# Order of an expert's gate and up products on TensorE: interleaved by contraction tile, or one after the other

**Trace summary.** How to read it: one execution, slowest core, us unless ns; L and a number is a source line. 1 busy time by engine, 2 the same in 40 slices (tenths; PEclk the granted TensorE clock), 3 DMA queues, 4 the chain that set the end, 5 groups by cost and what they waited for, 6 DMA issues and landing times.

```text
span 2588.3 us, 32566 instructions
## 1 busy us (share of the span) xinstructions
PE 2186.5 (84%) x13188; PEld 1505.8 (58%) x13188; DVE 895.9 (35%) x1311; ACT 686.6 (27%) x999; POOL 37.2 (1%) x57
## 2 busy tenths in 40 slices
PE   7898778778788997777778698979999899888998
PEld 6776433223257864333223486655997776656987
DVE  4533100000034432000000363445674554354663
ACT  4332111111143321111111351132443441132443
POOL 0000000000000000000000000000000000000000
PEclk9999888888888997987888799979999899979999
DMA  7144699999981446999999830044551510045540
GB/s 285 49 167 173 282 429 427 429 429 428 427 305 66 163 162 251 429 429 429 429 428 428 327 110 0 0 163 130 165 184 52 212 66 0 1 163 164 186 164 17
DMA packets 136785, 591.95 MB, mean 229 GB/s; under 512 B 5584, under 2 KB 54816, under 8 KB 112112
## 3 DMA queue, kind: packets, MB, share of 16 engines
q1 hardware_dynamic: 135584, 586.89, 57.3%
q0 software_dynamic: 1104, 3.70, 0.4%
HBM read 589.51 MB, written 1.05 MB: 228 GB/s over the span
## 4 chain that ended last, share of the span: by engine, by line
issue 46%; PE 28%; DMA 21%; DVE 2%; POOL 1%; ACT 1%; SPq 1%; DVEq 0%; POOLq 0%; ACTq 0%
DMA ring<-in_w_up 18%; PE ps L536 14%; PE ps L1001 9%; DMA ring<-in_w_down 3%; PE ps L1017 1%; PE ps L1027 1%; POOL stat L627 1%; PE ps L991 1%; PE ps L973 0%; PE ps L955 0%; SPq L699 0%; DVE ring_lo L512 0%; ACT slab_hi L507 0%; DMA pos_i<-in_positions 0%; PE ps L553 0%
## 5 line engine op out<-in xcount | busy, mean ns | idle before, releaser
L1001 PE MATMUL ps<-ring,area 128*32 128x512 f32 x1984 | 326.1, 735 | 102.8 <-DMA ring<-in_w_up 84.0
L512 DVE TENSOR_TENSOR ring_lo<-ring,slab_hi 128x2048 fp32r<-128x2048 f32 x128 | 292.9, 2291 | 292.6 <-ACT slab_hi L507 289.0
L507 ACT ACTIVATE slab_hi<-ring 128x2048 fp32r<-128x2048 f32 x128 | 243.2, 1909 | 325.6 <-PE ps L536 308.0
L1001 PEld LDWEIGHTS ps<-ring,area 128*32 128x32 f32 x1984 | 79.9, 130 | 314.7 <-issue 185.6
L536 PE MATMUL ps<-hT_hi,slab_hi 128*128 128x256 f32 x832 | 239.5, 288 | 9.8 <-DVE hT_lo L529 9.8
L536 PE MATMUL ps<-hT_lo,slab_hi 128*128 128x256 f32 x832 | 238.7, 287 | 0.0
L536 PE MATMUL ps<-hT_hi,ring_lo 128*128 128x256 f32 x832 | 238.6, 287 | 0.0
L1167 ACT ACTIVATE area<-ps 128x512 f32<-128x512 f32 x32 | 19.1, 597 | 654.5 <-PE ps L1001 654.5
L1017 PE MATMUL ps<-ring,area 128*32 128x512 f32 x1024 | 130.6, 637 | 65.8 <-DVE area L1430 44.9
L1430 DVE TENSOR_TENSOR area<-area,ps 128x256 f32<-128x256 f32 x32 | 13.5, 421 | 481.3 <-ACT area L1169 481.3
L536 PEld LDWEIGHTS ps<-hT_hi,slab_hi 128*128 128x128 f32 x832 | 163.4, 196 | 11.1 <-issue 11.1
(11 more groups left out here) (343 smaller groups left out, 3234.4 us busy)
## 6 DMA issues: line engine op xcount, KB each, us to landing
ring<-in_w_up SPq DMA_DIRECT2D x64, 2048.0 KB, 20.5
ring<-in_w_down SPq DMA_DIRECT2D x64, 2048.0 KB, 25.4
ring<-in_w_gate SPq DMA_DIRECT2D x60, 2048.0 KB, 15.0
ring<-in_w_in SPq DMA_DIRECT2D x22, 2048.0 KB, 12.1
ring<-in_w_ffn_up SPq DMA_DIRECT2D x44, 1024.0 KB, 7.9
ring<-in_w_ffn_down SPq DMA_DIRECT2D x10, 2048.0 KB, 7.9
ring<-in_xattn_w_kv SPq DMA_DIRECT2D x8, 2048.0 KB, 17.7
ring<-in_w_out SPq DMA_DIRECT2D x8, 1024.0 KB, 5.0
```

What stands on the lines that cost most here:

```text
L507: return m.nc.scalar.activation(hi, whole, ACT.Copy)
L512: return m.nc.vector.tensor_tensor(lo, whole, hi, ALU.subtract)
L1001: ins = mm(ps[32 * g:32 * g + CAP, 1, :], m.tokT[:, k, :], gate_up[s][:, k % 4, (g % 2) * BANK:(g % 2 + 1) * BANK], start=k == 0, stop=k = ...
```

**Old kernel.**

| what | value |
|---|---|
| time, median of 3 runs | 2590.45 us (2586.55 to 2595.28) |
| profiled execution | 2590.0 us, span 2588.3 us |
| mean granted TensorE clock | 0.900 |
| TensorE busy, share of the span | 2186.5 us, 84% |
| products of line 1001 (gate and up), busy | 326.1 us in 1984 records |
| idle before line 1001, of it waiting for up slabs | 102.8 us, 84.0 us |
| products of line 1017 (down), busy | 130.6 us in 1024 records |
| share of the chain that ended last: loads of w_up | 18% |

**Task.**

```python
D_MODEL, SEQ, DEPTH, N_EXPERTS, EXPERT_FF, EC_FACTOR = 1024, 256, 2, 16, 1024, 2

def expert_choice_moe(h, w_router, w_gate, w_up, w_down):
    b, s, _ = h.shape
    cap = EC_FACTOR * s // N_EXPERTS                     # 32
    logits = jnp.einsum('bsd,de->bse', h, w_router, preferred_element_type=jnp.float32)
    aff = jax.nn.softmax(logits, axis=-1)
    gates, idx = lax.top_k(aff.transpose(0, 2, 1), cap)
    b_ix = jnp.arange(b)[:, None, None]
    xs = h[b_ix, idx]
    a = jnp.einsum('becd,edf->becf', xs, w_gate)
    u = jnp.einsum('becd,edf->becf', xs, w_up)
    y = jnp.einsum('becf,efd->becd', jax.nn.silu(a) * u, w_down)
    y = y * gates[..., None].astype(y.dtype)
    return jnp.zeros_like(h).at[b_ix, idx].add(y)

def first_block(x, ...):
    for l in range(DEPTH):
        x = x + ...                                       # mixer and cross attention
        x = x + expert_choice_moe(rms_norm(x, ffn_norm_g[l]), w_router[l], w_gate[l], w_up[l], w_down[l])
    return rms_norm(x, final_norm_g)
```

**Patch.** The loop over contraction tiles and parts becomes one loop over 32 indices: the 16 products of parts 0 and 1 (gate), alternating, for all eight contraction tiles, and then the 16 of parts 2 and 3 (up). The products themselves, the waits for slabs and the signals that free slots stay as they are and move with their products.

```diff
-        for k in range(KD):
-            for g in range(4):
-                s = 2 * (g // 2) + k // 4
-                if k % 4 == 0 and g % 2 == 0:
-                    slab_landed(s)
-                ins = mm(ps[32 * g:32 * g + CAP, 1, :], m.tokT[:, k, :],
-                         gate_up[s][:, k % 4, (g % 2) * BANK:(g % 2 + 1) * BANK], start=k == 0, stop=k == KD - 1)
-                if k % 4 == 3 and g % 2 == 1 and (s >= GATE_SLOTS or not first):
-                    ins.then_inc(m.free[s] if s < 3 else m.s("gu_full"), 1)
+        for i in range(4 * KD):
+            g, k = i // (2 * KD) * 2 + i % 2, i // 2 % KD
+            s = 2 * (g // 2) + k // 4
+            if k % 4 == 0 and g % 2 == 0:
+                slab_landed(s)
+            ins = mm(ps[32 * g:32 * g + CAP, 1, :], m.tokT[:, k, :],
+                     gate_up[s][:, k % 4, (g % 2) * BANK:(g % 2 + 1) * BANK], start=k == 0, stop=k == KD - 1)
+            if k % 4 == 3 and g % 2 == 1 and (s >= GATE_SLOTS or not first):
+                ins.then_inc(m.free[s] if s < 3 else m.s("gu_full"), 1)
```

**Outcome.** Change in run time: +0.85%.

The kernel with the change takes 2612.43 us (median of 4 runs, 2612.06 to 2614.26), that of before beside it 2590.47 us: a ratio of 1.0085 (95% interval 1.0068 to 1.0103), some 22 us slower. The profiled execution has a span of 2612.6 us at a mean granted clock of 0.919.

The account below looks back on a forecast made before the run. The prediction took the weight stream, 29.3 us an expert, to bound the expert stages. 2590 us plus 13.7 us for the stream's late start in two layers gave 2604, plus 2 us for the clock 2606 us, range 2597 to 2632.

Parts of the forecast that it names:

- the loss lies at the start of each layer's stage: Start of each layer's expert stage: the stream's first up-slab request comes about 6.85 us later, never regained; most experts stay hidden.
- the later experts would hide behind the stream: Expert stages after the start: TensorE needs 21.4 + 6.85 = 28.3 us an expert, still inside the weight stream's 29.3 us.
- the 1 us forecast: Later experts: the room between TensorE's forecast 28.3 us an expert and the weight stream's 29.3 us.
- The late stream, priced at 6.85 us per layer: Start of each layer's stage: expert 0's up products come after all gate products, delaying the next up-slab request by about 6.85 us.
- The sum of 13.7 us for two layers: Both layers' stage starts: the stream's delay of about 6.85 us each is the whole loss, giving 2604 us before the clock.
- the upper tail: Every expert: a clock dip adds 2 us to 28.3, passing the stream's 29.3 by about 0.9; some 28 us more, 2632 us.
- the 28.3 us forecast for full clock: TensorE's time per expert after the change: 21.4 us plus 6.85 us, as the gate and up run grows to 13.7 us.
- The forecast's way to an unchanged time: Stage start: earlier-freed gate slots and full clock leave a loss of few us, about 2591 us; within 0.3% had chance 0.11.

**Why the prediction was right in direction and range, and short in its sum.**

The kernel became 22 us slower (2590.5 to 2612.4 us); 2606 us was predicted, with a range of 2597 to 2632.

**Main cause: two column strips of TensorE work where four did.** The gate and up products of an expert lie on four strips of 32 columns; gate has two of them, up the other two. With gate made first, only two have work at nearly any time. The run of these products grew from about 7 us at full clock to 12.3 (13.9 where a low clock falls into it). With gate still first, but both halves spread over all four strips (their sums then do not lie apart), the kernel took 2591.8 us, as before. With gate and up mixed but only two strips in use it took 2629.1 us; there the slots of the gate slabs also come free later. So what makes the kernel slower is the strips, not that gate comes first. The Trainium skill, TensorEngine Tiling (Array Packing), section Key Properties, says that the tiles of the array work independently and can load and multiply in parallel. The trace agrees: a record's share of the run is about 0.11 us on four strips, 0.21 on two (a pair every 0.43 us), 0.46 where a product takes all columns.

**That the loss lies at the start of each layer's stage of 16 experts: right.** Later an expert takes TensorE 29.0 us and the weight stream 29.3 to 29.4. With the new order only from expert 3 on, the kernel took 2590.2 us. That the later experts would hide behind the stream was said, and held, but with 0.3 to 0.4 us to spare, not the 1 us forecast.

**The late stream, priced at 6.85 us per layer: right in size, in part by luck.** At the start of a layer's stage the stream stands idle until the up products of expert 0 free a slot. The forecast let that request move by all that the run of gate and up products would grow, 6.9 to 13.7 us at full clock. At full clock the run takes 12.3 us, and the request moved by only 5.1 us: so it was in layer 1 (3.9 to 9.0 us behind expert 0's first product). In layer 0 it moved by 6.8 us (3.9 to 10.7), because a low clock (0.66 from 290 to 295 us) fell into the run and added 1.7 us. The next request that the stream waits for, for the gate slabs of expert 2, moved by 6.7 us in layer 0 (27.0 to 33.7) and 6.6 us in layer 1; in layer 1 the low clock fell into expert 0's down products (5.2 us against 3.64). In the first 100 us of the stage the stream carried 356 and 358 GB/s in place of 389, which is 7.7 and 7.2 us of its time at 429 GB/s. With the new order in experts 0 to 2 alone it carried the same 356 and 358, the stages grew by 7.6 and 8.1 us and the kernel took 2606.6 us.

**The step that failed: that the late stream was all.** The sum of 13.7 us for two layers took it for granted that TensorE keeps up with the stream, so that only the stream's delay counts. In the first three experts TensorE itself lost 17.5 us per layer (68.6 to 86.1 us), more than the stream did, and fell behind it. In the old order it catches up, at 21 to 23 us an expert against the stream's 29.3; it did so within one expert when the old order came back at expert 3. In the new order it gains 0.35 us an expert, about 4 us by the end of the stage, and its products never wait for a slab again. So the stages grew by 12.7 and 13.9 us instead of 6.85 each: about 8 us for the late stream (the 7.6 and 8.1 above) and 5 to 6 us that TensorE still lags at the end.

**The clock.** That a dip of the clock in every expert would cost 28 us more was the upper tail. Dips did come, three in two experts, 1.7 us each (13.94 and 12.25 us for the same run, 5.34 and 3.64 us for the down products), so that experts last 28.2 and 29.8 us in turn. They did not push TensorE past the stream's 29.3 us, because without dips an expert would take 26.5 us by this (28.2 - 1.7, an estimate) and not the 28.3 us forecast for full clock: the run is 12.3 us long, not 13.7. Without dips TensorE would also have caught up with the stream within the stage. The dips thus have a share in the lag, but by the lost margin and not as 28 us on top. No run here takes them away, so that share is worked out, not shown. One dip in layer 0 followed a stretch in which TensorE was busy 0.74 of 2.80 us: the granted clock stood at 0.54 for the next 3.7 us, which is the lower of its two levels for most of it. But the dip at 317.6 us (0.60 until 321.7) followed a gap of only 0.64 us, so what brings them on stays open.

**The forecast's way to an unchanged time, gate slabs that are asked for earlier, did not come.** The first gate slot comes free 33.7 us after the layer's first product, later than the 27.0 of before. The product that frees it comes sooner in the order, but on two strips the order is worked off more slowly, so it lies as far from the start of expert 1's run (5.5 us, 5.6 before), and that run itself starts later.

**What to carry to other kernels.**

Here products on different column strips ran in parallel only while near neighbours in the instruction order used different strips: before regrouping such a loop, count how many strips each stretch of the new order has. And a stage that is bound by a stream on average may have a start that is not: where slabs are already there, the compute engine's speed counts in full, and what it loses there comes back only as fast as its margin over the stream allows (here 0.35 us an expert against a lag of about 10 us, the 17.5 lost less some 8 of the stream).

**What the runs showed of the hardware beyond the expected.**

At the switch from gate to up, products start out of program order. All gate products precede all up products in the program; in expert 0 of layer 0 the first pair of up records starts at 296.31 us, while pairs of gate records still start at 296.72, 297.15 and 297.58. For four steps, from 296.3 us on, four strips are busy, so that the run has 28 steps of 0.43 us in place of 32: 12.0 us and the end of the last record, 12.3 measured, instead of 13.7. The Trainium skill, TensorE: Matmul & The Clock Gate, section The mechanism (in Part 3), says that matmuls start and end strictly in program order; on these strips the trace shows otherwise for the starts (the ends are modelled), and the measurement decides.
